# One-core two-block kernel: new work orders on six engine queues, head rows broadcast by DMA, and a norm taken per token half

### What is the reference?

```python
def rmsnorm_2(x, w):
    y = x * lax.rsqrt(jnp.mean(x * x, axis=-1, keepdims=True) + EPS)
    return y * w

def first_block(x, ...):
    for l in range(2):
        h = rmsnorm(x, norm_mix[l])
        proj = h @ w_in[l]
        ...
        x = x + mix @ w_o[l]
        u = relu(rmsnorm(x, norm_mlp[l]) @ w_up[l])
        x = x + (u * u) @ w_down[l]
    return rmsnorm(x, norm_final)

def lru_mlstm_layer(x, ...):
    x_l, x_m, z = jnp.split(x @ w_in, [2048, 4096], axis=-1)
    y_l = rglru(causal_conv(x_l, ...), ...)
    ...
    h = mlstm_chunkwise(q, k, v, ig, lf)
    y_m = o * rmsnorm_2(h, m_norm)
    return (concatenate([y_l, y_m]) * silu(z)) @ w_out

def rglru(x, w_a, b_a, w_x, b_x, lam):
    r = sigmoid(einsum('bsni,nij->bsnj', xb, w_a) + b_a)
    i = sigmoid(einsum('bsni,nij->bsnj', xb, w_x) + b_x)
    log_a = -8.0 * r * softplus(-lam)
    a = exp(log_a)
    u = sqrt(-expm1(2.0 * log_a)) * (i * x)
    ...

def second_block(x, ...):
    x = x + lru_mlstm_layer(rmsnorm_2(x, e_norm), ...)
    x = x + ssd_layer(rmsnorm_2(x, o_norm), ...)
    return rmsnorm_2(x, final_norm)
```

### What does the change do?

- Start: `x` comes in four loads of both halves, the first weight unit comes and is split in two halves, the first two units are interleaved with the turns of `x`, and constants move to other queues or behind the fourth weight unit.
- Stage of the gates: ScalarE and VectorE take weight splits, gate sigmoids, roots and the norm's parts in another order, and two turns come two steps earlier.
- Heads of the matrix memory: the row vectors of the four heads are no longer broadcast by a product with a picked identity column; GpSimd's queue writes them to memory and reads each back over all partitions, into `cos` and `sin`.
- The last two units of the output projection run first for one token half, then for the other, and the add, squares, root, reciprocal, factor and first turns of the last layer's norm follow per half.
- Last layer: one root stands ahead of a weight split, and one sigmoid stands a group later.

Some semaphores of like use are joined (`sums_made`, `squares_added`, `ident_in`).

```diff
...
@@ -626,14 +627,16 @@
-            sp.dma_start(ident[:, :], A["c_ident"]).then_inc(sem("ident_in"), 16)
+            rows = A["x"][0].rearrange("(t p) d -> p t d", t=2)
             for c in range(4):
-                for th in range(2):
-                    sp.dma_start(x[:, th, 512 * c:512 * c + 512], A["x"][0, th * P:th * P + P, 512 * c:512 * c + 512]
-                                 ).then_inc(sem(f"x_dma{c}"), 16)
-                if c < 2:
-                    weight_unit(first_gemm, 0, 0, c)
-            weight_group(first_gemm, 0, 1)
+                cols = slice(512 * c, 512 * c + 512)
+                sp.dma_start(x[:, :, cols], rows[:, :, cols]).then_inc(sem(f"x_dma{c}"), 16)
+                if c == 0:
+                    src = A["w_in"][0, 0]
+                    sp.dma_start(raw[:, 0, 0:1024], src[:, 0:1024]).then_inc(sem("raw_first"), 16)
+                    sp.dma_start(raw[:, 0, 1024:2048], src[:, 1024:2048]).then_inc(sem("raw0"), 16)
+                else:
+                    weight_unit(first_gemm, 0, c // 2, c % 2)
             for s in plan:
...
@@ -734,7 +737,7 @@
                     pool.memset(ones[:, :], 1.0).then_inc(sem("const"), 1)
-                    pool.wait_ge(sem("x_dma3"), 32)
+                    pool.wait_ge(sem("raw3"), 16)
                     rope_tables(0)
@@ -836,17 +839,30 @@
                     pool.wait_ge(sem("scanned"), KT)
-                    pool.wait_ge(sem("ident_in"), 16)
+                    pool.wait_ge(sem("ident_in"), 32)
                     own.then(pool.tensor_tensor(gate_pick, ident[:, 0:8], ident[:, 40:48], ALU.add))
...
                     pool.tensor_tensor(gate_pick, gate_pick, ident[:, 120:128], ALU.add).then_inc(sem("pick_in"), 1)
+
+                    def head_rows(h):
+
+                        wait(pool, sem("m_w"), h)
+                        for e, dst in enumerate((cos, sin)):
+                            pool.dma_start(dst[:, :], head_out[h:h + 1, e * S:e * S + S].broadcast_to([P, S])
+                                           ).then_inc(sem("m_b"), 16)
+                    pool.wait_ge(sem("m_rows"), 1)
+                    pool.dma_start(head_out, m_rows).then_inc(sem("m_rows_out"), 16)
+                    pool.wait_ge(sem("m_rows_out"), 16)
+                    head_rows(0)
                     for h in range(M_H):
+                        if h < M_H - 1:
+                            head_rows(h + 1)
                         pool.wait_ge(sem("m_sq"), h + 1)
...
                                                     ALU.add))
-                        wait(pool, sem("m_ss"), h)
+                        wait(pool, sem("sums_made"), h)
                         pool.tensor_tensor(osum[:, :], squares[:, 0:S], squares[:, S:2 * S], ALU.add
-                                           ).then_inc(sem("m_add"), 1)
+                                           ).then_inc(sem("squares_added"), 1)
                 if s["kind"] == "ssd":
...
@@ -1018,7 +1034,8 @@
                 if k == "load":
-                    act.dma_start(columns[:, 0:KT], A["vectors"][:, 0:KT]).then_inc(sem("gain_in"), 16)
+                    act.dma_start(ident[:, :], A["c_ident"]).then_inc(sem("ident_in"), 16)
+                    act.dma_start(columns[:, 0:KT], A["vectors"][:, 0:KT]).then_inc(sem("ident_in"), 16)
                     act.wait_ge(sem("const"), 2)
@@ -1118,27 +1135,32 @@
                     act.wait_ge(sem("const"), 2)
-                    act.wait_ge(sem("gain_in"), 16)
+                    act.wait_ge(sem("ident_in"), 32)
                     X0 = T["x_low"] - (6 if l else 0)
...
                         turned_high(0, s["turned"], X0)
-                        act.wait_ge(sem("raw0"), 16)
+                        act.wait_ge(sem("raw_first"), 16)
                         act.activation(whi[:, 0, 0:1024], raw[:, 0, 0:1024], ACT.Copy).then_inc(sem("hi_first"), 1)
                         turned_high(1, s["turned"], X0)
+                        act.wait_ge(sem("raw0"), 16)
                         act.activation(whi[:, 0, 1024:2048], raw[:, 0, 1024:2048], ACT.Copy).then_inc(sem("hi_ready"), 1)
-                        high_unit(U + 1)
                         turned_high(2, s["turned"], X0)
+                        act.wait_ge(sem("raw1"), 16)
+                        act.activation(whi[:, 1, 0:1024], raw[:, 1, 0:1024], ACT.Copy).then_inc(sem("hi_first"), 1)
                         turned_high(3, s["turned"], X0)
-                        act.wait_ge(sem("x_dma3"), 32)
-                        act.dma_start(columns[:, KT:n_rows], A["vectors"][:, KT:n_rows]).then_inc(sem("columns_in"), 16)
-                        act.dma_start(lru_c[:, 0, :], A["vectors"][:, n_rows:n_rows + KT]).then_inc(sem("columns_in"), 16)
+                        act.activation(whi[:, 1, 1024:2048], raw[:, 1, 1024:2048], ACT.Copy).then_inc(sem("hi_ready"), 1)
                     else:
...
                             high_unit(U + t // 4 + 2)
+                        if l == 0 and t == 4:
+                            act.dma_start(columns[:, KT:n_rows], A["vectors"][:, KT:n_rows]
+                                          ).then_inc(sem("columns_in"), 16)
+                            act.dma_start(lru_c[:, 0, :], A["vectors"][:, n_rows:n_rows + KT]
+                                          ).then_inc(sem("columns_in"), 16)
                         if l == 0 and t in (6, 10):
@@ -1177,9 +1199,14 @@
                     act.wait_ge(sem("const"), 2)
-                    act.wait_ge(sem("x_sum"), T["x_sum"] + 1)
-                    act.activation(rs[:, 1, :], rs[:, 0, :], ACT.Sqrt, bias=eps[:, :], scale=1.0 / D
-                                   ).then_inc(sem("x_std"), 1)
+                    for th in range(2):
+                        act.wait_ge(sem("evacuated"), e_G0 + 20 + th + 1)
+                        wait(act, sem("x_sq"), T["x_sq"] - 2 + th)
+                        act.activation(sq[:, th].rearrange("p a b -> p (a b)"), x[:, th, 1536:2048], ACT.Square,
+                                       accum_out=ss[:, th, 3:4]).then_inc(sem("x_sq"), 1)
+                        act.wait_ge(sem("x_sum"), T["x_sum"] + th + 1)
+                        act.activation(rs[:, 1, th:th + 1], rs[:, 0, th:th + 1], ACT.Sqrt, bias=eps[:, :], scale=1.0 / D
+                                       ).then_inc(sem("x_std"), 1)
                     gain = column(s["gain"], 0, KT)
@@ -1204,29 +1231,32 @@
                     def group(p, c):
-                        if s.get("pre") in E_AT:
-                            e_weights(E_AT[s["pre"]] + 2 * p + c)
+                        at = E_AT[s["pre"]] + 2 * p + c if s.get("pre") in E_AT else -9
+                        behind_roots = at - 1 in ROOTS_AT
+                        if at >= 0 and not behind_roots:
+                            e_weights(at)
+                        if s.get("pre") == "xl" and p == 0 and c == 0:
+                            high_unit(2 * s["G0"] + 2)
                         if s.get("turned") and isinstance(p, int) and p == 0 and c == 0:
...
                         if s.get("pre") == "xl" and g == 0:
-                            high_unit(2 * s["G0"] + 2)
                             gained_squares(3)
-                            high_unit(2 * s["G0"] + 3)
                             act.wait_ge(sem("x_sum"), T["x_sum"] + 1)
...
                             act.activation(rs[:, 0, :], rs[:, 1, :], ACT.Sqrt).then_inc(sem("x_r1"), 1)
+                            high_unit(2 * s["G0"] + 3)
                         elif s.get("ssd_end") and g == 0:
...
                             high_unit(2 * s["G0"] + 3)
-                            z_sigmoid(2 * s["ssd_end"] + 1)
                             y_deviation(s["ssd_end"])
...
                             high_unit(2 * s["G0"] + 5)
+                            z_sigmoid(2 * s["ssd_end"] + 1)
                         elif s.get("ssd_end") and g in (2, 3):
@@ -1236,16 +1266,23 @@
                             split_high(1)
+                        elif behind_roots:
+                            high_unit(2 * (s["G0"] + g + 1) + 1)
                         elif s["next"] is not None or not (isinstance(p, int) and 2 * p + c == s["ng"] - 1):
                             high_parts(s["G0"] + c + 1, p)
-                        if s.get("pre") in E_AT and E_AT[s["pre"]] + g in GATES_AT:
-                            lru_sigmoids(GATES_AT.index(E_AT[s["pre"]] + g))
+                        if at in GATES_AT and not behind_roots:
+                            lru_sigmoids(GATES_AT.index(at))
                         if s.get("pre") in ("xl", "xm"):
...
                             row_in()
-                        if s.get("pre") in E_AT:
-                            e_pieces(E_AT[s["pre"]] + g)
+                        if at in ROOTS_AT:
+                            e_weights(at + 1)
+                            if at + 1 in GATES_AT:
```

(142 more changed lines are left out.)

### What does the profiler show before the change?

One profiled execution on the slowest core, in us unless ns is written; L12 is line 12 of the kernel. 1 busy time (PEld: TensorE's weight loads), 2 busy tenths in 40 slices (PEclk: granted clock), 3 DMA queues, 4 the chain that ended last, 5 costly groups with the idle time before them and its releaser, 6 DMA issues.

```text
span 3480.0 us, 44791 instructions
## 1 busy us (share of the span) xinstructions
PE 3450.3 (99%) x18270; PEld 2880.5 (83%) x18270; DVE 2245.4 (65%) x2173; ACT 1609.3 (46%) x1784; POOL 667.5 (19%) x554
## 2 busy tenths in 40 slices
PE   9999999999999999999999999999999999999998
PEld 7777888888887777888888888888888788887887
DVE  5666646464655666646464657876767475885786
ACT  5555333333344555333333345744454444564564
POOL 1221000000000221000000000490000059773560
PEclk9999999999999999999999999999999999999999
DMA  6444555555555444555555554545444455554554
GB/s 228 145 164 168 182 193 184 191 187 188 185 187 184 145 164 164 185 190 189 186 192 183 189 197 173 179 182 183 181 158 145 169 182 188 194 191 173 186 201 151
DMA packets 94926, 626.82 MB, mean 180 GB/s; under 512 B 11072, under 2 KB 13376, under 8 KB 21536
## 3 DMA queue, kind: packets, MB, share of 16 engines
q1 hardware_dynamic: 84096, 601.99, 48.0%
q0 software_dynamic: 3168, 11.41, 1.0%
q10 hardware_dynamic: 7488, 10.95, 1.0%
HBM read 622.14 MB, written 2.16 MB: 179 GB/s over the span
## 4 chain that ended last, share of the span: by engine, by line
PE 94%; DVE 2%; ACT 2%; DMA 1%; issue 1%; POOL 0%; SPq 0%; DVEq 0%; ACTq 0%; POOLq 0%
PE ps L2456 27%; PE ps L2458 14%; PE ps L2414 8%; PE ps L2415 8%; PE ps L2416 8%; PE ps L2514 3%; PE ps L2553 2%; PE ps L2887 2%; PE ps L2889 2%; PE ps L2554 2%; PE ps L2888 2%; PE ps L2555 2%; PE ps L2490 2%; PE ps L2491 2%; PE ps L2492 2%; PE ps L2516 1%
## 5 line engine op out<-in xcount | busy, mean ns | idle before, releaser
L2456 PE MATMUL ps<-act,whi 128*128 128x512 f32 x4384 | 1551.4, 396 | 2.4 <-DVE wlo L1475 2.4
L2458 PE MATMUL ps<-act,wlo 128*128 128x256 f32 x4384 | 1234.2, 282 | 0.0
L1475 DVE TENSOR_TENSOR wlo<-raw,whi 128x2048 fp32r<-128x2048 f32 x400 | 933.1, 2356 | 454.8 <-ACT whi L994 434.2
L2456 PEld LDWEIGHTS ps<-act,whi 128*128 128x128 f32 x4384 | 824.1, 188 | 200.2 <-issue 5.1
L994 ACT ACTIVATE whi<-raw 128x2048 fp32r<-128x2048 f32 x350 | 667.6, 1912 | 531.0 <-DMA raw<-in_w_down 307.9
L2458 PEld LDWEIGHTS ps<-act,wlo 128*128 128x128 f32 x4384 | 822.9, 188 | 0.7
L875 ACT ACTIVATE whi<-raw 128x2048 fp32r<-128x2048 f32 x219 | 417.8, 1913 | 286.7 <-DMA raw<-in_o_w_in 99.9
L1482 DVE TENSOR_TENSOR wlo<-raw,whi 128x2048 fp32r<-128x2048 f32 x169 | 400.7, 2376 | 141.4 <-ACT whi L875 141.4
L2414 PE MATMUL ps<-whi,act 128*128 128x512 f32 x1152 | 456.0, 396 | 1.4 <-DVE act L1567 1.4
L2415 PE MATMUL ps<-wlo,act 128*128 128x512 f32 x1152 | 455.1, 395 | 0.0
L2416 PE MATMUL ps<-whi,act 128*128 128x512 f32 x1152 | 455.1, 395 | 0.0
(11 more groups left out here) (437 smaller groups left out, 4448.2 us busy)
## 6 DMA issues: line engine op xcount, KB each, us to landing
raw<-in_w_up SPq DMA_DIRECT2D x128, 1024.0 KB, 4.8
raw<-in_w_down SPq DMA_DIRECT2D x128, 1024.0 KB, 4.8
raw<-in_o_w_in SPq DMA_DIRECT2D x80, 1024.0 KB, 4.8
raw<-in_e_w_in SPq DMA_DIRECT2D x64, 1024.0 KB, 4.8
raw<-in_w_in SPq DMA_DIRECT2D x60, 1024.0 KB, 4.8
raw<-in_w_o SPq DMA_DIRECT2D x32, 1024.0 KB, 4.8
raw<-in_e_w_out SPq DMA_DIRECT2D x32, 1024.0 KB, 4.8
raw<-in_o_w_out SPq DMA_DIRECT2D x32, 1024.0 KB, 4.8
```

The lines of the kernel that those rows point to most:

```text
L1475: dve.tensor_tensor(wlo[:, slot, :], raw[:, slot, :], whi[:, slot, :].bitcast(F32), ALU.subtract).then_inc(sem("lo_ready"), 1)
L2456: pe.matmul(ps[:, b + f, :], whi[:, slot, w], a[:, kt, :, :].rearrange("p a t -> p (a t)"), start=(kt == 0), stop=False)
L2458: ins = pe.matmul(ps[:, b + f, S:2 * S], wlo[:, slot, w], a[:, kt, 0, :], start=False, stop=(kt == KT - 1))
```

### What were the times without the change?

| what | value |
|---|---|
| time, median of 3 runs | 3482.57 us (3481.18 to 3485.38) |
| the profiled execution: own time, span | 3482.27 us, 3480.0 us |
| TensorE matmul, weight load | 3450.3 us (99%), 2880.5 us (83%) |
| VectorE, ScalarE, GpSimd | 2245.4 us (65%), 1609.3 us (46%), 667.5 us (19%) |
| granted TensorE clock | 0.999 |
| DMA, mean | 180 GB/s |
| chain of waits | TensorE 94%, VectorE 2%, ScalarE 2%, DMA 1%, issue 1% |

### Did it help?

| | before | after |
|---|---|---|
| median | 3481.97 us (3481.18 to 3485.96, 7 runs) | 3470.90 us (3466.78 to 3472.93, 7 runs) |
| the profiled execution: own time, span | 3482.27 us, 3480.0 us | 3471.85 us, 3470.1 us |

What follows compares the result with a forecast made beforehand. The prediction took TensorE, hardly ever without a matmul, as the bound; heads 4, norm 2.5, start 1.5, gate stretch 3 and last layer 1 summed to 12 us, so 3470.5 us, range 3465 to 3478.

Steps and rivals of the forecast that it cites:

- the broadcast of the heads' rows frees 4 us of TensorE: Matrix memory's heads: eight TensorE records, 4.5 us, go to DMA, with the round trip's latency mostly hidden; 4 us gained.
- the norm by halves gives 2.5 us: Norm ahead of the last layer: the first half's chain falls under the second half's matmuls; 2.5 us gained in all.
- turns that go under the wait: Norm ahead of the last layer: half of TensorE's 3.84 us of turns falls under the remaining wait, 1.9 us.
- 0.6 us off the wait: Norm ahead of the last layer: TensorE's wait of 3.45 us gets 0.6 us shorter.
- the start gives 1.5 us: Start of the kernel: with fewer small loads competing, the fourth unit's split and so the start gain 1.5 us.
- The fourth weight unit's split, which was named as the gate: Start: ScalarE's split at 21.95 still gates the third unit; expected to gain 1.5 us.
- the half transfer advances the first product by over a microsecond: Start: loading the first weight unit by halves brings the first product, at 11.63 before, over a microsecond earlier.
- the gate stretch gives 3 us: Recurrent layer's gates: the new order of ScalarE and VectorE returns about half of 6.5 us idle, 3 us.
- the last layer gives 1 us: Last layer: the new orders return about 1 us of TensorE's 3 us of idle time.
- both terms that were a share of idle time: Gate stretch, 3 us of 6.5 us idle, and last layer, about 1 us of 3 us idle.

### Why the total came out near the forecast, and which steps missed

The change made the kernel 11.1 us faster (3481.97 to 3470.90 us), and 12 us had been forecast. The cause is a sum of small seams of a TensorE that is otherwise hardly ever without work (busy for 99% of the span), none of them more than about a third of it; one part of the change, the new order in the stage of the gates, cost 3.2 us. Eight traces, of the kernels before and after and of six with parts of the change, were cut at the same products into the same stretches; these are the means over the traces with the old and with the new form of a part (the last row leaves out the kernel with both splits moved ahead of the roots):

| part | old, us | new, us | difference |
|---|---|---|---|
| last layer: order of sigmoid and deviation | 694.9 | 691.5 | -3.5 |
| heads' rows off TensorE | 216.0 | 212.6 | -3.4 |
| last output block and norm by halves | 38.2 | 35.6 | -2.6 |
| start | 47.2 | 45.3 | -1.8 |
| into the gates' stage: split and block gain earlier | 61.1 | 59.3 | -1.7 |
| wait ahead of the second attention layer | 32.8 | 31.6 | -1.1 |
| order of gates, roots and splits | 155.1 | 158.3 | +3.2 |

They add up to -10.9 us. Point by point:

- **That the broadcast of the heads' rows frees 4 us of TensorE** was right, with 3.4 measured. Four products of two records each, 4.5 us, left. The round trip through memory stayed hidden: the rows were made at 2569.41 and read at 2582.21 us. TensorE paid back 0.9 us in three short waits in the heads. With this part alone the heads took 3.6 us less.
- **That the norm by halves gives 2.5 us** came true only on average, and by luck: 1.9 us were forecast for turns that go under the wait and 0.6 us off the wait. In the pair of traces from before and after, both at the full clock, the time from the last product ahead of the norm to the first one behind it went from 7.04 to 5.59 us, a gain of 1.5 us: the wait of 3.45 us and the turns of 3.84 us became two turns of 2.05 us with waits of 0.42, 0.34 and 0.72 us, and the last of these, behind the turns, had not been counted. In three other traces with the old norm the granted clock fell behind that wait, and the old form took 1.4 to 1.6 us longer than in the first trace. No trace with the halves has a fall there: the change also removed the idle time that could bring the clock down, which the forecast did not see. Of the clock gate, the Trainium skill ("TensorE: Matmul & The Clock Gate", What's actually happening) says that the array runs at half rate by default and that activity releases the throttle, on a window that runs free of the kernel; four traces of one wait, with the clock down in three, agree with that.
- **That the start gives 1.5 us** was right in size, with 1.8 on average and 1.1 in the pair of traces from before and after; with the old start put back, together with two other seams, it took 1.6 us more than in the changed kernel. The fourth weight unit's split, which was named as the gate, moved from 21.95 to 20.39 us. But the step that the half transfer advances the first product by over a microsecond missed: it began at 11.11 in place of 11.63 us, 0.5 us earlier.
- **That the gate stretch gives 3 us**, about half of its 6.5 us of idle time, was wrong; this step failed. The stretch got 1.5 us longer: 1.7 us were gained on the way in and 3.2 us were lost in the stage itself to the new order of ScalarE and VectorE.
  - On the way in, a weight split was taken out of the way of the norm ahead of the gates. TensorE's wait of 1.7 us for that norm's factor stands in the three traces without this part; it is gone in four of the five with it and 1.0 us in the fifth. No run undid this part alone.
  - In the stage, the order did end the two waits of 1.4 us for the sigmoids, as was forecast. But it split a group's two weight units one ahead of the roots and one behind them (the roots are ScalarE's activations for the recurrence). The roots with their table loads hold ScalarE for 7 us (2197.93 to 2204.96), so VectorE stood idle for 4.25 us ahead of the second low part, the remainder that it takes of each split. VectorE has little slack there (busy for 152.77 of 185 us), and TensorE then waited 1.0, 2.6 and 1.9 us for low parts, against 0.9 and 1.1 before.
  - In the pair of traces from before and after, TensorE's waits in the stage rose in sum only from 4.8 to 5.6 us. Most of the loss there is the clock: around the two longer waits it fell to 1.2 GHz (0.62 of full speed as the mean of one stretch of 3 us), so that a dozen pairs of products took 0.5 to 0.64 in place of 0.35 us, some 3 us in all. In two other traces with this order the clock fell once and the third wait was longer, 3.0 us; the stage took as long.
  - Put into the kernel before alone, the order made the stage 3.45 us slower; undone in the changed kernel, it brought the stage back to 155.1 and the time down to 3468.1 us; and with both splits moved ahead of the roots the stage took 151.9 us, 3.3 under the old order, with no fall of the clock, and the kernel 3464.5. With the way in, that is more than the gain that the forecast had counted on, but with another order than the change has.
  - What the forecast overlooked is that idle time was read off as if any new order would return part of it; the wait next in line, for VectorE's low parts at 0.9 and 1.1 us, stood in the same trace.
- **That the last layer gives 1 us** was mis-sized, again as a share of idle time. It gave 3.5 us. Two waits, 1.4 us for the activations ahead of the middle output projection and 0.8 us ahead of the last one, both ended on the chain from the norm's root on ScalarE. Taking the sigmoid and one weight split out of its way removed both; with the old order put back, both waits returned and the products around them took 3.0 us more.
- **Not forecast at all** was a term of 1.1 us: ahead of the second attention layer TensorE's first product now waits for one residual block fewer to be added. The wait stood as 0.9 us of "issue", with no releaser, in the profile before; put back together with the start and the norm, it returned, and the stretch took 32.8 us again.

That the total was near the forecast is in part luck: 3.6 of the 4.5 us missed in the gate stretch (1.5 lost where 3 were to be gained) were made up by 2.5 us in the last layer and 1.1 us ahead of the second attention layer. The mechanism was right for the heads, right in part for the norm and the start, and wrong in the gate stretch; both terms that were a share of idle time, there and in the last layer, were far off.

One term stays open. In the changed kernel's trace the stage behind the gates took 219.7 us, in all seven others 222.4: each pair of products there took 0.349 in place of 0.353 us, over the whole stage. In that trace the quicker pace begins behind the wait of 1.9 us in the gates. It came neither with the new order of the gates alone nor with the changed kernel without the new last layer, so it is not put down to the change.

### What carries over to other kernels?

On a queue that works in a fixed order, put the splits that feed the bottleneck engine ahead of long work such as a chain of activations with table loads, both of them and not one: what stands behind the long work reaches the next engine late, and the delay is handed on. Before a share of idle time is counted as gained, look up which wait ends next once the first is gone. Where TensorE's clock falls behind a wait, that wait costs more than its length; read the granted clock beside it.

### What did the runs show of the hardware?

- The clock's fall is not fixed by the wait's length alone: behind the same wait of 3.45 us it fell in three traces of four. Behind the second wait in the gates it fell in two traces (2.60 and 2.57 us long) and not in two others (2.59 and 2.56 us). The wait of 1.9 us ended at 2246.97; the granted clock was still 1.00 from 2247 to 2248 and 0.57 as the mean from 2248 to 2252, while behind the same wait of 1.97 us with the old order of the last layer it stayed at 1.00.
- Pairs of products of 512 and 256 columns ran at one of two paces, 0.349 or 0.353 us, and kept it over long stretches, as over the whole stage behind the gates. In the first block the traces of before and after have the same pace at the same place; behind the gates it differed.
- In the changed kernel's trace a VectorE operation on 128x128 took 2.02 us, where the one just before it took 0.29 and the same one in other traces 0.28; it had begun 0.03 us after a GpSimd operation:

```profile
2109.62 0.29 DVE L1720 TENSOR_SCALAR xdiag<-ident,rs 128x128 f32<-128x128 f32 x1 [0.27 <-ACT rs L1247]
2109.79 6.05 POOL L808 TENSOR_SCALAR x<-x,rs 128x2048 f32<-128x2048 f32 x2 [102.41 <-ACT rs L1248]
2109.82 2.02 DVE L1721 TENSOR_SCALAR xdiag<-ident,rs 128x128 f32<-128x128 f32 x1
```

TensorE's wait of 1.0 us on the way into the gates' stage came from it; the four other traces with the new order there have no such wait. The first of the two GpSimd operations merged in the second line ended at 2111.76, and VectorE's at 2111.84. In the trace from before the change those two operations began as close together (2114.54 and 2114.57 us), and VectorE's took 0.28 us. The Trainium skill ("SBUF — State Buffer", SBUF: two separate sides) says that VectorE, in an operation in a two-port mode or with two inputs from SBUF, and GpSimd share a pair of ports under an exclusive lock, which the operation that starts first holds to its end. The slow operation, which ended 0.08 us after GpSimd's, agrees with that, and the quick ones do not, so the cause is left open.
